# A conv/attention/mixture-of-experts block: the slot table built from bf16 indicators beside the shared expert

**Trace summary.** One profiled execution on the slowest core, in us unless ns is written; L12 is line 12 of the kernel. 1 busy time (PEld: TensorE's weight loads), 2 busy tenths in 40 slices (PEclk: granted clock), 3 DMA queues, 4 the chain that ended last, 5 costly groups with the idle time before them and its releaser, 6 DMA issues.

```text
span 1853.2 us, 28900 instructions
## 1 busy us (share of the span) xinstructions
PE 1788.0 (96%) x7675; PEld 1260.8 (68%) x7676; DVE 1035.9 (56%) x1847; ACT 710.1 (38%) x1240; POOL 271.8 (15%) x210
## 2 busy tenths in 40 slices
PE   6999998999999999899899999999999999999998
PEld 5788865687888645445567667677676676776675
DVE  5389668676322125555455667645465565576553
ACT  5212347514311112100344556444444454465442
POOL 0000000000000000000122232233322222222232
PEclk9999989999999999999999999999999999999999
DMA  4211111011141211510487889977777888789973
GB/s 156 91 46 46 40 29 41 7 52 35 51 153 51 105 73 57 204 40 23 173 279 264 288 280 370 357 251 249 237 270 269 272 286 290 253 299 357 350 255 48
DMA packets 99223, 324.21 MB, mean 175 GB/s; under 512 B 15392, under 2 KB 48288, under 8 KB 74208
## 3 DMA queue, kind: packets, MB, share of 16 engines
q1 hardware_dynamic: 68816, 241.89, 34.3%
q0 software_dynamic: 28048, 73.20, 16.7%
q10 hardware_dynamic: 2304, 8.39, 1.1%
HBM read 299.02 MB, written 56.89 MB: 192 GB/s over the span
## 4 chain that ended last, share of the span: by engine, by line
PE 87%; DMA 6%; DVE 3%; ACT 2%; issue 1%; SPq 0%; ACTq 0%; DVEq 0%
PE ps L404 24%; PE ps L421 15%; PE ps L930 14%; PE ps L959 6%; DMA main<-w_up 5%; PE ps L843 5%; PE ps L874 5%; PE ps L391 4%; PE ps L948 3%; PE ps L856 2%; PE ps L383 2%; PE ps L1015 1%; PE ps L411 1%; PE ps L361 1%; ACT probs L529 1%
## 5 line engine op out<-in xcount | busy, mean ns | idle before, releaser
L421 PE MATMUL ps<-main,rest 128*128 x736 | 331.2, 593 | 0.0
L449 DVE TENSOR_TENSOR w_lo<-main,w_hi (+1 forms) x256 | 296.7, 1219 | 26.2 <-ACT w_hi L443 26.1
L404 PE MATMUL ps<-w_hi,x_hi 128*128 (+1 forms) x752 | 301.5, 401 | 4.5 <-DVE x_lo L675 3.5
L404 PE MATMUL ps<-w_hi,x_lo 128*128 (+1 forms) x752 | 294.4, 392 | 0.0
L404 PE MATMUL ps<-w_lo,x_hi 128*128 (+1 forms) x752 | 293.7, 391 | 0.0
L443 ACT ACTIVATE w_hi<-main (+1 forms) x256 | 257.0, 1061 | 37.4 <-SPq L294 36.5
L421 PEld LDWEIGHTS ps<-main,rest 128*128 128x128 f32 x736 | 132.7, 190 | 132.2 <-issue 132.2
L684 DVE SCALAR_TENSOR_TENSOR rest<-rest,ps 128x256 f32<-128x256 f32 x93 | 61.9, 666 | 193.4 <-ACT rest L568 192.7
L675 DVE TENSOR_TENSOR x_lo<-ps,x_hi 128x512 fp32r<-128x512 f32 x188 | 121.1, 686 | 82.0 <-ACT x_hi L544 82.0
L404 PEld LDWEIGHTS ps<-w_hi,x_hi 128*128 128x128 f32 x752 | 141.7, 188 | 33.1 <-issue 6.6
L404 PEld LDWEIGHTS ps<-w_hi,x_lo 128*128 128x128 f32 x752 | 141.3, 188 | 30.1
(11 more groups left out here) (238 smaller groups left out, 2510.9 us busy)
## 6 DMA issues: line engine op xcount, KB each, us to landing
main<-w_gate SPq DMA_DIRECT2D x64, 1024.0 KB, 6.9
main<-w_up SPq DMA_DIRECT2D x64, 1024.0 KB, 9.7
main<-w_down SPq DMA_DIRECT2D x64, 1024.0 KB, 11.7
g_raw<-w_in SPq DMA_DIRECT2D x16, 512.0 KB, 3.8
x_first<-x SPq DMA_DIRECT2D x8, 512.0 KB, 8.0
ag_raw<-w_in SPq DMA_DIRECT2D x8, 512.0 KB, 7.0
wo_sb<-w_o SPq DMA_DIRECT2D x1, 4096.0 KB, 15.4
main<-x SPq DMA_DIRECT2D x8, 512.0 KB, 3.3
```

Of the source, the lines that this page charges most:

```text
L404: mm = pe.matmul(ps[2 + par][:, :], xp[:, cols], gu_cols(wp, e, k), start=(k == 0 and i == 0), stop=(k == KD - 1 and i == 2))
L421: mm = pe.matmul(ps[4 + n][:, :], hsT2[par][:, P * k:P * k + P], dn_cols(e, k, n), start=(k == 0), stop=(k == KF - 1))
L449: dve.tensor_tensor(w_lo[:, bass.ds((e % 2) * GU + j * PIECE, PIECE)], raw_gu[:, bass.ds((e % NGU) * GU + j * PIECE, PIECE)], w_hi[:, bass ...
```

**Timings so far.**

| what | value |
|---|---|
| median of 3 runs | 1858.48 us (1858.1 to 1860.84) |
| the profiled execution: its time, its span | 1855.08 us, 1853.2 us |
| PE busy | 1788.0 us (96%), 7675 instructions |
| DVE busy | 1035.9 us (56%), 1847 instructions |
| ACT busy | 710.1 us (38%) |
| chain that ended last, by engine | PE 87%, DMA 6%, DVE 3%, ACT 2% |
| chain, L383 (the slot table's matmul) | 2% |

**Reference program.**

```python
def moe_ffn(h, ...):
    hf = h.reshape(n, d)
    scores = jax.nn.sigmoid((hf @ w_router).astype(jnp.float32))
    ...
    _, idx = lax.top_k(masked, TOP_K)
    ...
    dest = pad_start[sorted_e] + jnp.arange(nk) - start[sorted_e]
    slot_tok = jnp.full((n_slots,), n, jnp.int32).at[dest].set((order // TOP_K).astype(jnp.int32))
    slot_w = jnp.zeros((n_slots,), jnp.float32).at[dest].set(wts.reshape(nk)[order])
    ...
    def expert_block(args):
        tok, w, e = args
        xb = h_pad[tok]
        y = (jax.nn.silu(xb @ w_gate[e]) * (xb @ w_up[e])) @ w_down[e]
        return y * w[:, None].astype(y.dtype)

    yb = lax.map(expert_block, (slot_tok.reshape(n_blocks, DISPATCH_BLOCK),
                                slot_w.reshape(n_blocks, DISPATCH_BLOCK), block_expert))
    routed = jax.ops.segment_sum(yb.reshape(n_slots, d), slot_tok, num_segments=n + 1)[:n]
    shared = (jax.nn.silu(hf @ w_sh_gate) * (hf @ w_sh_up)) @ w_sh_down
    return (routed + shared).reshape(b, s, d)
```

**Modification.** The indicators of a pair are written in bf16, so a pair takes 128 columns of memory instead of 256, and the ring has 20 pairs, 12 in the old buffer and 8 in the row that held the norm's gain. In steps 4 to 6 VectorE makes the first 12 pairs of the step ahead of the product of gate and up, and the other 10 (8 in the last step) behind it, ahead of the adds of down; TensorE multiplies the 12 between gate/up and down and the rest behind down. As bf16 can't hold a token's number, the first indicator carries the row plus one and the second a power of two that names the tile; `token_table` takes the sum apart again, with eight more operations. The stores of the last two tiles are issued by SyncE instead of ScalarE. On ScalarE and VectorE the copies of block 1's turned rows stand ahead of the wait for the stores and of the splitting of block 1's weights.

```diff
--- before.py
+++ after.py
@@ -34,7 +34,10 @@
 RING = 38656
 CONV = 38536
 ROW = D + EXP
-PAIR_RING = 6
+PAIR_RING = 20
+PLACE_STEPS = 3
+PER_STEP = 22
+PER_HALF = 12
 GROUPS = 8
 PER_GROUP = EXP // GROUPS
 TOP_K = 8
@@ -176,7 +179,7 @@
         x_hi = nc.alloc_sbuf_tensor_at("x_hi", [P, 2 * D], F32R, offset=main_at + 4 * (RING + 4096))
         x_lo = nc.alloc_sbuf_tensor_at("x_lo", [P, 2 * D], F32R, offset=main_at + 4 * (RING + 6144))
         y_sb = [slot_mem[:, 0:D], wring[:, 3 * D:4 * D]]
-        pair_t = [slot_mem[:, 2 * P * i:2 * P * (i + 1)] for i in range(PAIR_RING)]
+        pair_t = [(slot_mem if i < 12 else gate_row)[:, P * (i % 12):P * (i % 12 + 1)].bitcast(BF16) for i in range(PAIR_RING)]
         wr_sb = wring[:, 4096 + 2048:4096 + 2048 + 512].rearrange("p (k e) -> p k e", k=KD)
         wshd_sb = wring[:, 4096:4096 + 2048].rearrange("p (k n) -> p k n", k=KF)
         wshgu_sb = wring[:, 0:4096].rearrange("p (g k f) -> p g k f", g=2, k=KD)
@@ -190,7 +193,7 @@
         tri = cst[:, C_TRI:C_TRI + P]
         ones = cst[:, C_ONE:C_ONE + P]
         iota = cst[:, C_IOTA:C_IOTA + P]
-        row_less_big = cst[:, C_ROW:C_ROW + NT]
+        row_plus_one = cst[:, C_ROW:C_ROW + 1]
         eps = cst[:, C_EPS:C_EPS + 1]
         st = sb("st", 160)
 
@@ -256,6 +259,8 @@
         b8 = sel_sum[:, 64:64 + NT * TOP_K]
         j8 = sel_sum[:, 128:128 + NT * TOP_K]
         b8_i = sel_sum[:, 192:192 + NT * TOP_K].bitcast(I32)
+        found = sel_sum[:, 256:256 + MAXBLK]
+        found_t = sel_sum[:, 384:384 + MAXBLK]
 
         def load_ag(sp, c):
 
@@ -374,6 +379,11 @@
                                    probsT[(2 * u + hh) % 4][:, P * i:P * i + P], start=(i == 0), stop=(i == n - 1))
             mm.then_inc(s["o_done"], 1)
 
+        def placed(step, part):
+
+            first = PER_STEP * step
+            return (range(first, first + PER_HALF), range(first + PER_HALF, min(first + PER_STEP, NT * TOP_K)))[part]
+
         def place(pe, n):
 
             pe.wait_ge(s["pair_ready"], 2 * n + 2)
@@ -547,10 +557,10 @@
             act.wait_ge(s["hsT_done"], b + 2)
             act.activation(hsT2[par], ps[7][:, 0:F], ACT.Copy).then_inc(s["hsT_ev"], 1)
 
-        def store_acc(act, j):
-
-            act.wait_ge(s["acc_ready"], 2 * (j + 1))
-            act.dma_start(out_t[j], x2[:, j, :]).then_inc(s["acc_first" if j < NT // 2 else "acc_out"], 16)
+        def store_acc(eng, j):
+
+            eng.wait_ge(s["acc_ready"], 2 * (j + 1))
+            eng.dma_start(out_t[j], x2[:, j, :]).then_inc(s["acc_first" if j < NT // 2 else "acc_out"], 16)
 
         def all_blocks(eng, nblk, body):
 
@@ -662,8 +672,8 @@
             t, pair = n // TOP_K, pair_t[n % PAIR_RING]
             if n >= PAIR_RING:
                 dve.wait_ge(s["pair_done"], n - PAIR_RING + 1)
-            dve.tensor_scalar(pair[:, 0:P], iota, j8[:, n:n + 1], None, ALU.is_equal).then_inc(s["pair_ready"], 1)
-            dve.tensor_scalar(pair[:, P:2 * P], iota, b8[:, n:n + 1], row_less_big[:, t:t + 1], ALU.is_equal, ALU.mult).then_inc(s["pair_ready"], 1)
+            dve.tensor_scalar(pair[:, 0:P], iota, j8[:, n:n + 1], row_plus_one, ALU.is_equal, ALU.mult).then_inc(s["pair_ready"], 1)
+            dve.tensor_scalar(pair[:, P:2 * P], iota, b8[:, n:n + 1], 2.0 ** (8 * t + 1), ALU.is_equal, ALU.mult).then_inc(s["pair_ready"], 1)
 
         def next_rows(dve, b, u):
             dve.tensor_copy(idx_g[:, u:u + 1], idx_all[:, bass.ds(b, 1)]).then_inc(s["idx_ready"], 1)
@@ -740,6 +750,8 @@
                 gu_in(sp, e, e)
             for e in range(NDN - 1):
                 dn_in(sp, 1, e)
+            for j in range(NT - 2, NT):
+                store_acc(sp, j)
             sp.wait_ge(s["tab_ready"], 3)
 
             for e in range(2, 4):
@@ -997,6 +1009,9 @@
                 if i == 4:
                     pe.wait_ge(s["tab_ready"], 1)
                     pe.transpose(ps[5][0:1, P:2 * P], r_eb, ident).then_inc(s["blk_done"], 1)
+                if 4 <= i < 4 + PLACE_STEPS:
+                    for n in placed(i - 4, 0):
+                        place(pe, n)
                 if i >= 1:
                     j = i - 1
                     pe.wait_ge(s["shh_ready"], j + 1)
@@ -1015,8 +1030,8 @@
                             mm = pe.matmul(ps[2 + n][:, :], hsT2[j % 2][:, P * k:P * k + P], wshd_sb[:, k, 512 * n:512 * n + 512],
                                            start=(k == 0), stop=(k == KF - 1))
                         mm.then_inc(s["shd_done"], 1)
-                if 4 <= i <= 6:
-                    for n in range(22 * (i - 4), min(22 * (i - 3), NT * TOP_K)):
+                if 4 <= i < 4 + PLACE_STEPS:
+                    for n in placed(i - 4, 1):
                         place(pe, n)
 
             pe.sem_inc(s["gu_done"], 1)
@@ -1193,22 +1208,21 @@
                     if j >= 2:
                         act.wait_ge(s["shd_done"], 2 * (j - 1))
                     act.activation(hsT2[j % 2], ps[7][:, 0:F], ACT.Copy).then_inc(s["shT_ev"], 1)
-                if i >= 2:
+                if 2 <= i < NT:
                     store_acc(act, i - 2)
                 if i == NT - 1:
                     act.wait_ge(s["acc_first"], 16 * NT // 2)
                     first_block(act, 0, 0, None, split_hi, range(PIECES))
 
-            store_acc(act, NT - 1)
             act.wait_ge(s["tab_ready"], 3)
             nblk = act.value_load(end_i[0:1, EXP - 1:EXP], min_val=0, max_val=MAXBLK)
             act.sem_inc(s["hsT_ev"], 1)
             act.sem_inc(s["y_evA"], 1)
             copy_xT_act(act, 0, 0)
+            copy_xT_act(act, 1, 1)
             act.wait_ge(s["acc_out"], 16 * NT // 2)
             e1 = expert_of(act, 1)
             first_block(act, 1, e1, 0, split_hi, range(PIECES))
-            copy_xT_act(act, 1, 1)
             silu_act(act, 0, 0)
             copy_hT(act, 0, 0)
             first_block(act, 2, expert_of(act, 2), e1, split_hi, range(PIECES))
@@ -1419,7 +1433,15 @@
             def token_table():
                 dve.wait_ge(s["pair_done"], NT * TOP_K)
                 step(dve.memset(idx_all[:, MAXBLK:MAXBLK + 8], int(BIG)))
-                step(dve.tensor_scalar(idx_all[:, 0:MAXBLK], ps[6][:, 0:MAXBLK], BIG, None, ALU.add))
+                found_i, found_ti = found.bitcast(I32), found_t.bitcast(I32)
+                step(dve.tensor_copy(found, ps[6][:, 0:MAXBLK]))
+                step(dve.tensor_scalar(found_ti, found_i, 26, None, ALU.logical_shift_right))
+                step(dve.tensor_scalar(idx_all[:, 0:MAXBLK], found_ti, -8.0, 254.0, ALU.mult, ALU.add))
+                step(dve.tensor_scalar(idx_all[:, 0:MAXBLK], idx_all[:, 0:MAXBLK], 23, None, ALU.logical_shift_left))
+                step(dve.tensor_tensor(found, found, idx_all[:, 0:MAXBLK].bitcast(F32), ALU.mult))
+                step(dve.scalar_tensor_tensor(out=found, in0=found_ti, scalar=float(P), in1=found, op0=ALU.mult, op1=ALU.add))
+                step(dve.tensor_scalar(found_t, found, 0.5, BIG, ALU.is_lt, ALU.mult))
+                step(dve.scalar_tensor_tensor(out=idx_all[:, 0:MAXBLK], in0=found, scalar=-(16.0 * P + 1.0), in1=found_t, op0=ALU.add, op1=ALU.add))
                 dve.tensor_copy(idx_g[:, 0:4], idx_all[:, 0:4]).then_inc(s["idx_ready"], 1)
 
             def block_table():
@@ -1429,12 +1451,18 @@
 
 
             for t in range(NT + 1):
+                if 4 <= t < 4 + PLACE_STEPS:
+                    for n in placed(t - 4, 0):
+                        slot_pairs(dve, n)
                 if t < NT:
                     dve.wait_ge(s["shs_ready"], t + 1)
                     if t >= 2:
                         dve.wait_ge(s["shT_done"], t - 1)
                     dve.tensor_tensor(hs2[t % 2].rearrange("p (k q) -> p q k", k=KF), ps[t % 2][:, F:2 * F].rearrange("p (q k) -> p q k", k=KF),
                                       silu2[t % 2].rearrange("p (q k) -> p q k", k=KF), ALU.mult).then_inc(s["shh_ready"], 1)
+                if 4 <= t < 4 + PLACE_STEPS:
+                    for n in placed(t - 4, 1):
+                        slot_pairs(dve, n)
                 if t < 2:
                     route(dve, step, NT - 2 + t)
                 if t == 3:
@@ -1450,9 +1478,6 @@
                         dve.wait_ge(s["shd_done"], 2 * j + n + 1)
                         dve.tensor_tensor(x2[:, j, 512 * n:512 * n + 512], ps[2 + n][:, :], x2[:, j, 512 * n:512 * n + 512], ALU.add
                                           ).then_inc(s["acc_ready"], 1)
-                if 4 <= t <= 6:
-                    for n in range(22 * (t - 4), min(22 * (t - 3), NT * TOP_K)):
-                        slot_pairs(dve, n)
                 if t == 6:
                     token_table()
 
@@ -1460,9 +1485,9 @@
             dve.sem_inc(s["hs_ready"], 1)
             dve.sem_inc(s["y_evD"], 1)
             copy_xT_dve(dve, 0, 0)
+            copy_xT_dve(dve, 1, 1)
             e1 = expert_of(dve, 1)
             first_block(dve, 1, e1, 0, split_lo, range(PIECES))
```

(4 more changed lines are left out.)

**Effect.** Faster: a run takes 1.6% less time than it did.

The changed kernel takes 1827.78 us (median of 4 runs, 1826.31 to 1831.53) against 1858.29 us (4 runs, 1854.81 to 1860.84): a ratio of 0.9842, 95% interval 0.9825 to 0.9858, so 26 to 33 us less. The two profiled executions span 1853.2 and 1826.2 us, 27.0 us apart. On the page of the changed kernel TensorE is busy 22 us less, and VectorE as long as before (1036.1 us against 1035.9 us): the change saves no VectorE time, it takes VectorE's time off the path.

The account below looks back on a forecast made before the run. VectorE's two operations set the pace at 0.45 us a pair, all 29.07 us on the path; 26 us from the steps and 1 us net at the stage's end give 27 us off: 1831.5 us, 1827 to 1836 us.

Parts of the forecast that it names:

- VectorE's cost: Slot table's indicator pairs: VectorE's 128 operations stay, assumed at the same 0.45 us a pair, but run beside TensorE's work.
- The way to the other side: Slot table: bf16 writes double VectorE's time to 0.9 us a pair, kernel ends near 1862 us; chance of slower 0.02.
- what sticks out of a full step: Beside down, ten pairs stick out about 1 us; of 2.2 us bf16 matmuls about 1.5 us stays visible.
- The first step: First of three steps: adds end at 817.88 us, twelve pairs last until 823.3 us, down starts some 3 us later.
- The token table's extra operations: Token table: eight extra operations run under gate/up of tile 7 and cost nothing.
- The end of the stage: Between the last add and block 0's copy: ScalarE no longer issues the last store; 1 us net gain.
- its two terms: End of the stage: x_lo copy starts about 1.5 us sooner; SyncE loads expert 2 about 1 us later.
- In the loop behind it nothing changes: Loop behind the end of the stage: no change in time.

**Why the prediction was right, and which of its sizes were off.**

The time (1831.5 us forecast, 1827.78 us measured) and its cause agree. The main cause is overlap: VectorE needs 0.45 us for the two indicators of a pair before and after, 64 pairs about 29 us, and this stood between down and the next gate/up of the shared expert; now it runs beside them, and the three steps of the loop that hold the pairs last 26.8 us less. With the pairs made behind down again, all else as changed, the kernel took 1859.12 us, a ratio of 1.001 (0.9997 to 1.0023) to the kernel before: without the overlap nothing is left (some 6 of the 31 us lost are a lower clock in the gate/ups behind the pairs). With fp32 pairs and the overlap kept it took 1837.05 us, 20 us less than before. That the sum came so near is partly luck, as its terms missed in both directions.

- VectorE's cost, assumed unchanged at 0.45 us a pair: measured 0.45 us. The way to the other side, that bf16 would double it, did not come; nor did bf16 make it cheaper. The Trainium skill, VectorE: DVE Perf Modes, section "What auto-detection actually checks", has the modes 2×_1P and 4×_2P ask that every tensor of the operation be 16-bit; here the source is fp32 (128x128 bf16<-128x128 f32). The trace agrees: 0.34 and 0.28 us for the two operations of a pair, and the same 0.34 and 0.28 us where they wrote fp32 (in the kernel before 0.28 and 0.34 us).
- The step that was mis-sized is what sticks out of a full step. I put the bf16 matmul at 0.1 us, an assumption without a measurement, of which 1.5 us a step should stay visible, and let about 1 us of the ten pairs beside down stick out. The matmul takes 0.056 us (ten in 0.56 us), and of the ten pairs next to nothing sticks out: they take 0.70 us behind down instead of 0.56 us, since down begins 1.37 us behind gate/up, after the twelve multiplications and the turning of the product. The Trainium skill, TensorE: Matmul & The Clock Gate, section "Wait — 56ns, not 53.3ns?", gives 55.6 ns from start to start for 128 columns at the full clock; the trace agrees, at a granted clock of 1.00. So 1.4 us stays visible instead of 2.5 us; against it, the sum had nothing for turning the product of gate and up and copying it, 0.7 us a step. A step lasts 12.70 us, forecast "about 13 us"; gate/up of tile 7, the last of the shared expert, starts at 853.36 us, forecast 854.5 us.
- The first step, forecast to start its down 3 us later: 823.96 us against 821.42 us, as VectorE begins its pairs only at 817.50 us, behind the tables and the adds.
- The token table's extra operations (seven, counted as eight), forecast to cost nothing: they end at 856.21 us, 4 us before the gate/up over them does.
- The end of the stage, where SyncE instead of ScalarE issues the last stores, forecast at 1 us net (its two terms, 1.5 us gained and about 1 us lost, make 0.5 us): the x_lo copy of block 0's rows now starts with the end of the last add instead of 1.94 us behind it. SyncE issues the load of expert 2 18.30 us behind the start of the last shared gate/up instead of 16.68 us, so 1.6 us later, and up to the second routed gate/up nothing on the chain of waits stands behind it. The prediction had no term for the clock: the first two routed gate/ups ran in 7.10 and 7.36 us instead of 6.06 and 5.75 us, and in the profiled execution 0.2 us of the gain was left behind them. With the stores and copies alone changed on the kernel before it was 0.7 to 5.8 us faster, and its trace kept 1.9 us up to the same place. The size of this term stays open; 1 us is within what was measured.
- "In the loop behind it nothing changes": 935.45 us before and 935.83 us after in the profiled executions. But the loop is probably not the same from run to run. In two other kernels, with only the end of the stage undone and with only that changed, it took 941.1 and 941.5 us, nearly all of the difference in the last 260 us, and the runs of the kernel before lie between 1853.06 and 1863.51 us. So medians 30.5 us apart and traces 27.0 us apart can both come from the same gain; the interval, 26 to 33 us, holds both.

What the three parts are worth depends on their order. The overlap needs a longer ring: with 6 bf16 pairs the kernel took 1842.72 us, 14.9 us more than the changed kernel, as VectorE runs out of buffers while TensorE is in gate/up; 4.0 us of it is clock. That it must be 20 is not shown, as the fp32 pairs had a ring of 10 and TensorE did not wait for them. bf16 gives the 20 in the memory at hand and takes TensorE's share of a pair from 0.22 to 0.056 us, some 9 us; behind down, where VectorE sets the pace, it gave nothing.

**What to carry to other kernels.**

When two engines take turns and one waits for the other piece by piece, look at which of them sets the pace: making the waiting one faster brought nothing here, and moving the slower one's work beside other work brought most of its time (26.8 of 29 us, with the cheaper matmul). The buffer between them must hold what is to be made ahead while the other engine is busy: with 6 buffers instead of 20, 14.9 us came back. And the order of gains matters: the faster matmul paid only after the overlap was there.

**What the runs showed of the hardware that was not expected.**

A cheaper matmul can slow down its neighbours. With bf16 pairs behind down again, at the same pace of 0.45 us as the fp32 pairs of the kernel before, TensorE was busy 5.85 us of 10.30 us instead of 9.98 of 9.98, its granted clock over the first 22 pairs was 0.68 instead of 1.00, and the gate/up behind took 8.86 us instead of 6.88 us. With the overlap but a ring of 6 pairs, a down took 6.28 us instead of 3.70 us behind such a stretch, at a granted clock of 0.58. The full clock is 2.4 GHz, the lower level 1.2 GHz, and in both kernels TensorE had stood waiting for VectorE between short matmuls before it fell. Such a wait does not always bring the fall: with the ring of 6 the third step had the same hold of 3.2 us as the second, and its down ran at 1.00 in 3.70 us. What decides it, these runs do not show.
